# A hybrid encoder layer on eight cores: prior products in five visits over four banks, another load order at the start, and a last norm with its root woven in and two store queues

## The chip, the cores and the metric

The kernel runs on all 8 cores of one Trainium2 chip, one program for all. Each core computes 128 of the 1024 tokens and whatever of the earlier tokens these need; the cores do not talk to each other. The metric is the device time of the slowest core, in microseconds (us), as a median of runs.

## The reference

One post-norm layer: three parallel token mixers merged by gates, cross-attention into a memory, and a feed-forward part with a causal convolution. Cut to what matters:

```
z = x @ w_in + b_in            # q, k, v of two attentions, forget logits, SSM input su, gates
ya = forgetting_attention(fq, fk, fv, ff) @ w_fox_o
yb = glu(gelu(s5(su, ...)) @ w_ssm_glu)      # diagonal state space model
yc = chunk_attention(cq, ck, cv, rel_bias) @ w_ca_o
h  = (sig(g_fox) * ya + sig(g_ssm) * yb + sig(g_ca) * yc) @ w_o
x  = layer_norm(ALPHA * x + h)
x  = layer_norm(ALPHA * x + cross_attention(x, mem))
x  = layer_norm(ALPHA * x + conv_ffn(x))     # the last norm: rows of 1024 channels per token
```

The SSM input u = x @ w_su is needed for all tokens before a core's own, since the state at the core's first own token sums over them. This sum is not scanned: for each of 16 groups of states (t = 0 to 15) a table of decays TJ is multiplied with the 896 prior tokens' u, and VectorE reduces the products.

## The kernel before

Products in full precision are made in two ways: own tokens with plain float32 matmuls, everything that covers all tokens in three passes over rounded halves (XH, XL of x; WH, WL of the weights): ScalarE rounds the high part, VectorE subtracts to get the low part, TensorE multiplies high x high, high x low, low x high.

**Startup** (`pe_first`). x comes in 8 tiles of 128 channels (513 KB each, all 1026 tokens). SyncE's queue loads x tile k, then the 128 KB of weight slot 0 that belong to it, for k = 0 to 7. Slot 1 comes in two halves of 512 KB (`second`), each put behind the x tile that `SECOND_AFTER` names. For each tile TensorE makes three passes (line 593) over seven of the prior-token blocks, holding the sums in PSUM. The own-token products (`pe_own`, line 575) use both slots and the unrounded x; `OWN_ROUND` says before which tile's passes which own tiles are done, `OWN_LAST` which come at the end. Own tiles 0 to 3 need the first half of slot 1, tiles 4 to 7 the second. After that come the forget-gate product (line 605) and the second slot's prior blocks (line 622).

GpSimd waits for x tile `X_AHEAD`, loads the biases and thirteen small inputs in all, and then doubles angles seven times for the decay tables; VectorE uses these in `phases`, ends the tables with two multiplications into TT, and TensorE transposes TT (line 1688) in two batches of 16 behind the blocks that `TURN_AFTER` names; ScalarE copies each group of four from PSUM to TJ (line 1542).

**Blocks.** From there TensorE runs through a list of blocks, 24 matmuls each: keys (line 630) and values (line 622) of both attentions. ScalarE copies each out of PSUM banks 0 to 2. Between blocks stand visits to other work, by tables: the prior products of `G_AFTER` (line 669, `pe_prior`; four matmuls a tile, which the trace records as eight), each answered on VectorE by two multiplications (lines 682, 683) and two sums (line 687), then the start state, and from a fixed block on the scan (`SCAN_FIRST`), in which TensorE, VectorE and GpSimd hand each other tile after tile. A prior product of tile t may start when VectorE has used up tile t - 2, whose bank it takes.

**The end.** After the last down-projection VectorE forms the statistics of each token's row, centres four quarters of 256 channels (line 1293), makes 1 / sqrt from ScalarE's square root by a reciprocal and one Newton step on single columns (lines 1296 to 1300, each waiting for the one ahead of it), scales and shifts the four quarters (line 1303), and SyncE stores each when it is ready (line 1351).

Of the kernel before, what the change touches and what calls it, by code (L numbers as in the profile page):

```python
# [21 lines left out]
ALU = mybir.AluOpType  # L22
# [133 lines left out]
OUTER = 7  # L156
OWN_ROUND, OWN_LAST = {3: (0, 1), 5: (2, 3), 7: (4, 5)}, (6, 7)
SECOND_AFTER = (2, 5)
FF_BANK = 0
# [49 lines left out]
G_AFTER = {}  # L209
for _t, _b in enumerate([1, 1, 2, 2, 3, 3] + [4, 4, 5, 6, 7, 8, 9, 10, 10, 11]):  # L210
    G_AFTER.setdefault(FIRST[SLOT0["fk"] + 1] + _b, []).append(_t)
# [24 lines left out]
EXP_STEP, SIN_STEP, STEP_STEP = 3, 14, 21  # L236
X_AHEAD = 4
DOUBLED_STEPS = 7 * 6
# [30 lines left out]
def hybrid_layer(nc, xT, x_own, memT, w_slots, w_ff, b_ff, b_cols, su_bias, valid_u, valid_k, fox_halo_mask,  # L269
                 ca_mask, ca_halo_mask, halo_on, g_row, b_row, back_count, lam_re, lam_im, log_dt, b_re, b_im, c_re, c_im,  # L270
                 ssm_d, rel, rel_halo, conv, ln_cols, cum_scratch, out):
    with ExitStack() as ctx:
# [117 lines left out]
        def raw_piece(q):  # L390
# [46 lines left out]
        ln3 = {n: sem("ln3_" + n) for n in ("params", "turned", "copied", "stats", "step", "sqrt",  # L437
                                              "scaled", "shifted")}
        xa = {n: sem("xa_" + n) for n in ("s", "max", "nmax", "exp", "rsum", "p", "t", "copied",
                                          "halo_cols", "pv", "out")}  # L440
        conv_step, gelu_done = sem("conv_step"), sem("gelu_done")
        gained, up_rows = sem("ln1_gained"), sem("up_rows")
        out_stored = sem("out_stored")
# [215 lines left out]
        def pe_prior(pe, t):  # L659

            pe.wait_ge(tj_copied, TABLE_GROUPS)
            if t >= 2:
                pe.wait_ge(g_used, t - 1)
            pe.wait_ge(u_free, 2 * NPB)
            for c in range(2):
                for g in range(2):
                    j0 = (2 * t + c) * P + 64 * g
                    c0 = 32 * t + 16 * g
                    mm = pe.matmul(bank(4 + t % 2)[64 * g:64 * g + 64, c * 16 * NPB:(c + 1) * 16 * NPB],  # L669
                                   TJ[:, j0:j0 + 64], utok[:, :, c0:c0 + 16], start=True, stop=True)  # L670
            mm.then_inc(g_done, 1)

        def dve_prior(dve, t):

            g = bank(4 + t % 2)[:, 0:32 * NPB].rearrange("p (n c) -> p n c", c=16)
# [12 lines left out]
            rs.then_inc(g_used, 1)  # L688
# [423 lines left out]
        def act_up_rows(act, i):  # L1112

            m = STAGE_PAIRS["up"][i]
            wait_pair(act, m)
            act.activation(up_shift(i), pair_out(m, OWN + 2)[:, :, OWN:OWN + 2], ACT.Copy).then_inc(up_rows, 1)
            act.wait_ge(up_rows, 3 * i + 1)
            if i == 0:
                act.wait_ge(lns[1]["rstd"], 2)
            for f in range(2):  # L1120
                act.activation(ur[:, i % 2, f, :], LNT[:, 3 * OWN:4 * OWN], ACT.Identity,
                               bias=up_shift(i)[:, f, 0:1], scale=up_shift(i)[:, f, 1:2]).then_inc(up_rows, 1)

# [163 lines left out]
        def dve_rows(dve, chain):  # L1287
# [3 lines left out]
            dve.wait_ge(ln3["params"], 32)  # L1291
            for j in range(4):
                dve.scalar_tensor_tensor(quarter(YT, j), quarter(YT, j), stat(0), quarter(GROW, j), ALU.subtract,
                                         ALU.mult).then_inc(ln3["scaled"], 1)
            dve.wait_ge(ln3["sqrt"], 1)
            chain(dve.reciprocal(stat(4), stat(3)))
            chain(dve.tensor_tensor(stat(5), stat(4), stat(4), ALU.mult))
            chain(dve.tensor_tensor(stat(5), stat(5), stat(2), ALU.mult))
            chain(dve.tensor_scalar(stat(5), stat(5), -0.5, 1.5, ALU.mult, ALU.add))
            chain(dve.tensor_tensor(stat(4), stat(4), stat(5), ALU.mult))  # L1300
            for j in range(4):
                dve.wait_ge(ln3["scaled"], j + 1)
                dve.scalar_tensor_tensor(quarter(YT, j), quarter(YT, j), stat(4), quarter(BROW, j), ALU.mult,
                                         ALU.add).then_inc(ln3["shifted"], 1)

        def act_rows(act):
            act.wait_ge(ln3["step"], 1)
            act.activation(stat(3), stat(2), ACT.Sqrt).then_inc(ln3["sqrt"], 1)

        block = ctx.enter_context(nc.Block())  # L1310
# [3 lines left out]
        def _(sp_):  # L1314
# [27 lines left out]
            for n in range(2, N_SLOTS):  # L1342
# [5 lines left out]
                load(n)  # L1348
            for j in range(4):
                sp_.wait_ge(ln3["shifted"], j + 1)  # L1350
# [436 lines left out]
        def _(dve):  # L1787
# [321 lines left out]
            for i, m in enumerate(STAGE_PAIRS["up"]):  # L2109
# [5 lines left out]
                if i < UNSCALED:  # L2115
# [6 lines left out]
                    chain(TT(both, ps, rstd, ALU.mult))  # L2122
                    dve.wait_ge(up_rows, 3 * i + 3)
                    chain(TT(both, both, ur[:, i % 2], ALU.add))
# [126 lines left out]
```

## Time and profile before

| | us |
|---|---|
| median of 3 runs | 597.76 (596.83 to 600.48) |
| the profiled execution | 598.07 |
| span of its slowest core, core 2 | 596.3 |
| spans of the eight cores | 592.1 to 596.3 |
| TensorE busy | 580.2 (97% of the span) |
| VectorE, ScalarE, GpSimd busy | 328.5, 203.2, 113.9 |

The span runs from the first to the last instruction of a core. Starts and lengths below are from one execution. Ends of matmuls are modelled, so the start of the next group tells more than the length of one. In the order of time a bracket such as [1.96 <-ACT XH L1496] is the engine's idle time in front of that row and what ended it.

### The profile page before, as it was taken

To read this page: it belongs to the slowest core of one execution; us is meant where nothing else is said; L and a number is where in the kernel's file an instruction comes from. 1 tells how busy PE (TensorE), PEld (TensorE's weight loads), DVE (VectorE), ACT (ScalarE), POOL (GpSimd) and SP (SyncE) were. 2 spreads that over 40 slices of the span, in tenths; PEclk is the share of its full clock that TensorE was granted. 3 is DMA by queue.
4 is the path that set the end of the run, shared out by engine and by line. 5 is a ranking of instruction groups with operands and counts; after the bars stand their busy time and mean duration, and the time that the engine had idled before them with its cause. 6 is when DMAs were issued, how large, how long until landed. Compare 5 with 4: busy or idle time off the path is not lost.

```text
span 596.3 us, 11831 instructions; the slowest of 8 cores (592.1 to 596.3 us)
## 1 busy us (share of the span) xinstructions
PE 580.2 (97%) x4903; PEld 547.4 (92%) x4903; DVE 328.5 (55%) x850; ACT 203.2 (34%) x408; POOL 113.9 (19%) x233
## 2 busy tenths in 40 slices
PE   8899999999999999999999999999999999999994
PEld 7899988799999999987888999999999999999994
DVE  2569993364888871023651725543613177546894
ACT  2536404221222211234552545150424163114660
POOL 2387000000055573402312530000101000000000
PEclk9899999999999999999999999999999999999998
DMA  7924211010012325699996864999785999999201
GB/s 203 245 55 136 73 71 70 2 71 1 4 69 71 108 76 146 164 325 314 305 340 219 269 201 161 306 334 337 254 263 158 232 342 351 315 293 302 77 2 36
DMA packets 19830, 108.82 MB, mean 183 GB/s; under 512 B 3376, under 2 KB 4944, under 8 KB 8768
## 3 DMA queue, kind: packets, MB, share of 16 engines
q1 hardware_dynamic: 15584, 97.07, 50.0%
q0 software_dynamic: 3616, 10.93, 7.1%
q8 instruction: 39, 0.64, 0.4%
q14 instruction: 15, 0.12, 0.1%
q10 hardware_dynamic: 576, 0.06, 0.1%
HBM read 107.49 MB, written 0.56 MB: 181 GB/s over the span
## 4 chain that ended last, share of the span: by engine, by line
PE 82%; DVE 6%; POOL 5%; DMA 2%; issue 2%; ACT 1%; SPq 1%; DVEq 0%; POOLq 0%
PE PS L539 32%; PE PS L622 12%; PE PS L1752 8%; PE PS L630 8%; PE PS L1236 5%; PE PS L556 2%; PE PS L593 2%; DMA RAW<-in_w_slots 2%; PE PS L848 2%; PE PS L862 2%; DVE YG L752 2%; PE PS L669 1%; PE PS L910 1%; POOL HHX L796 1%; POOL HHX L797 1%
## 5 line engine op out<-in xcount | busy, mean ns | idle before, releaser
L622 PE MATMUL PS<-WH,XH 128*128 128x256 f32 x280 | 80.0, 286 | 0.0
L539 PE MATMUL PS<-XF,RAW 128*128 128x130 f32 (+1 forms) x704 | 79.0, 275 | 0.0
L539 PEld LDWEIGHTS PS<-XF,RAW 128*128 128x128 f32 x704 | 78.9, 191 | 0.0
L622 PE MATMUL PS<-WL,XH 128*128 128x256 f32 x280 | 78.5, 280 | 0.0
L622 PE MATMUL PS<-WH,XL 128*128 128x256 f32 x280 | 78.5, 280 | 0.0
L539 PE MATMUL PS<-XRES,RAW 128*128 128x130 f32 x512 | 60.0, 276 | 0.0
L539 PEld LDWEIGHTS PS<-XRES,RAW 128*128 128x128 f32 x512 | 58.3, 190 | 1.2 <-issue 1.0
L622 PEld LDWEIGHTS PS<-WH,XH 128*128 128x128 f32 x280 | 52.7, 188 | 2.4 <-issue 0.6
L622 PEld LDWEIGHTS PS<-WL,XH 128*128 128x128 f32 x280 | 52.8, 188 | 0.0
L622 PEld LDWEIGHTS PS<-WH,XL 128*128 128x128 f32 x280 | 52.7, 188 | 0.0
L630 PE MATMUL PS<-XH,WH 128*128 128x512 f32 (+1 forms) x128 | 46.7, 365 | 0.0
L630 PE MATMUL PS<-XH,WL 128*128 128x512 f32 (+1 forms) x128 | 46.0, 359 | 0.0
L630 PE MATMUL PS<-XL,WH 128*128 128x512 f32 (+1 forms) x128 | 46.0, 359 | 0.0
L956 DVE CUSTOM_DVE_ANT_0 SB<-PS,MB 128x1024 f32<-128x1024 f32 (+1 forms) x16 | 16.4, 1025 | 32.6 <-PE PS L848 17.2
L518 DVE TENSOR_TENSOR WKL<-RAW,WKH 128x1024 fp32r<-128x1024 f32 x16 | 18.9, 1221 | 20.5 <-ACT WKH L511 20.5
L785 POOL TENSOR_TENSOR YG<-T 128x130 f32<-128x130 f32 x16 | 7.5, 467 | 111.8 <-DVE T L737 111.7
L630 PEld LDWEIGHTS PS<-XH,WH 128*128 128x128 f32 x128 | 24.1, 188 | 3.6 <-issue 0.4
L630 PEld LDWEIGHTS PS<-XH,WL 128*128 128x128 f32 x128 | 24.1, 188 | 2.9
L630 PEld LDWEIGHTS PS<-XL,WH 128*128 128x128 f32 x128 | 24.1, 188 | 2.7
L1274 DVE TENSOR_TENSOR WDL<-RAW,WDH 128x1024 fp32r<-128x1024 f32 (+1 forms) x24 | 25.8, 1129 | 0.0
L1236 PE MATMUL PS<-WDH,HPH 128*128 128x256 f32 x88 | 25.0, 284 | 0.0
L1236 PE MATMUL PS<-WDL,HPH 128*128 128x256 f32 x88 | 24.9, 283 | 0.0
(383 smaller groups left out, 1249.5 us busy)
## 6 DMA issues: line engine op xcount, KB each, us to landing
RAW<-in_w_slots SPq DMA_DIRECT2D x86, 1024.0 KB, 8.2
XRAW<-in_xT SPq DMA_DIRECT2D x8, 513.0 KB, 8.5
MB<-cum_scratch POOLq DMA_DIRECT2D x8, 512.0 KB, 15.3
MB<-in_rel POOLq DMA_DIRECT2D x8, 320.0 KB, 6.8
RAW<-in_w_slots SPq DMA_DIRECT2D x8, 128.0 KB, 13.4
RAW<-in_w_slots SPq DMA_DIRECT2D x2, 512.0 KB, 13.3
MRAW<-in_memT POOLq DMA_DIRECT2D x1, 1024.0 KB, 17.6
XRES<-in_x_own POOLq DMA_DIRECT2D x1, 520.0 KB, 9.6
```

The costliest lines, as they stand in the source:

```text
L518: dve.tensor_tensor(WKL[HOME[n]][:, c], RAWS[HOME[n]][:, c], WKH[i % 2][:, c].bitcast(F32), ALU.subtract).then_inc(mem_lo, 1)
L539: mm = pe.matmul(dst[:, f, t], w[:, c0:c0 + P], x[:, k, t], start=(k == 0), stop=(k == nk - 1))
L556: mm = pe.matmul(dst[:, f, :], w[:, c0:c0 + P], cg[:, k, :], start=(k == 0), stop=(k == KD - 1))
L593: mm = pe.matmul(bank(block_bank(b))[:, 0:256], x_[:, k, P * b:P * b + P], w0_slice(w_, k), start=(k == 0 and x_ is xh and w_ is wh), stop ...
L622: mm = pe.matmul(dst[:, 0:256], x_[:, k, p0:p0 + P], w_(q)[:, w], start=(k == 0 and x_ is xh and w_ is wh), stop=(k == KD - 1 and x_ is xl))
L630: mm = pe.matmul(dst[:, 0:n], w_(q)[:, w], x_[:, k, p0:p0 + n], start=(k == 0 and i == 0), stop=(k == KD - 1 and i == 2))
L752: sc = dve.tensor_tensor_scan(yg(m), decay, yg(m), SP[:, (21 + m) * ST + j:(21 + m) * ST + j + 1], ALU.mult, ALU.add)
L848: mm = pe.matmul(PS[:, c0:c0 + w], q[r, p, HALO:OWN], keys[r, p, k0 + c:k0 + c + w], start=True, stop=(kind != "fox" or not last))
L956: dve.tensor_tensor_reduce(prob_tile(u)[:, 0:n], PS[:, c0:c0 + n], bias, 1.0, LOWEST, ALU.add, ALU.max, MX[:, b:b + 1]).then_inc(s_sum, 1)
L1236: mm = pe.matmul(dst, hp_tile(x, k), w, start=(k == 0 and i == 0), stop=(k == FF_TILES - 1 and i == 2))
L1274: dve.tensor_tensor(WDL[HOME[q // 2]][:, c0:c0 + w], raw_piece(q)[:, 0:w], WDH[d % WD_RING][:, 0:w].bitcast(F32), ALU.subtract).then_inc(w ...
L1752: mm = pe.matmul(dst[:, f, :], a, b, start=(k == 0 and t == 0), stop=(k == KD - 1 and t == 2))
```

## The change

Five edits in one:

- `SECOND_AFTER`: the halves of slot 1 are loaded behind x tiles 4 and 7 instead of 2 and 5. The own-token products come in two visits: tiles 0 to 3 before x tile 5's passes, 4 to 7 at the end; before, there were four visits of two.
- `X_AHEAD`: GpSimd waits for x tile 5 instead of 4.
- Prior products: four PSUM banks (4 to 7) instead of two, so tile t waits for tile t - 4; `G_AFTER` puts them behind five blocks (2, 3, 5, 7, 9, with 4, 3, 3, 3, 3 tiles) instead of eleven (1 to 11).
- The last norm: one centring step stands before each of the four small steps of the root, which were five; the Newton step takes its factor -1/2 into the squaring and 3/2 into the last product.
- Stores of quarters 1 and 3 are issued by ScalarE, 0 and 2 by SyncE. Two counters are merged into one, with no other wait.

```diff
-OWN_ROUND, OWN_LAST = {3: (0, 1), 5: (2, 3), 7: (4, 5)}, (6, 7)
-SECOND_AFTER = (2, 5)
+OWN_ROUND, OWN_LAST = {5: (0, 1, 2, 3)}, (4, 5, 6, 7)
+SECOND_AFTER = (4, 7)
...
-for _t, _b in enumerate([1, 1, 2, 2, 3, 3] + [4, 4, 5, 6, 7, 8, 9, 10, 10, 11]):
+for _t, _b in enumerate([2, 2, 2, 2, 3, 3, 3, 5, 5, 5, 7, 7, 7, 9, 9, 9]):
...
-X_AHEAD = 4
+X_AHEAD = 5
...
 def pe_prior(pe, t):
-            if t >= 2:
-                pe.wait_ge(g_used, t - 1)
+            if t >= 4:
+                pe.wait_ge(g_used, t - 3)
...
-                    mm = pe.matmul(bank(4 + t % 2)[...
+                    mm = pe.matmul(bank(4 + t % 4)[...
...
 def dve_rows(dve, chain):
-            for j in range(4):
-                dve.scalar_tensor_tensor(quarter(YT, j), quarter(YT, j), stat(0), quarter(GROW, j), ALU.subtract,
+            centre(3)
             dve.wait_ge(ln3["sqrt"], 1)
-            chain(dve.reciprocal(stat(4), stat(3)))
-            chain(dve.tensor_tensor(stat(5), stat(4), stat(4), ALU.mult))
-            chain(dve.tensor_tensor(stat(5), stat(5), stat(2), ALU.mult))
-            chain(dve.tensor_scalar(stat(5), stat(5), -0.5, 1.5, ALU.mult, ALU.add))
-            chain(dve.tensor_tensor(stat(4), stat(4), stat(5), ALU.mult))
+            root(dve.reciprocal(stat(4), stat(3)))
+            centre(0)
+            dve.wait_ge(ln3["root"], steps)
+            root(dve.scalar_tensor_tensor(stat(5), stat(4), -0.5, stat(4), ALU.mult, ALU.mult))
+            centre(1)
+            dve.wait_ge(ln3["root"], steps)
+            root(dve.tensor_tensor(stat(5), stat(5), stat(2), ALU.mult))
+            centre(2)
+            dve.wait_ge(ln3["root"], steps)
+            root(dve.scalar_tensor_tensor(stat(6), stat(5), 1.5, stat(4), ALU.add, ALU.mult))
+            dve.wait_ge(ln3["root"], steps)
...
 def act_rows(act):
+            for j in (1, 3):
+                act.wait_ge(ln3["shifted"], j + 1)
+                act.dma_start(out[:, j * 256:(j + 1) * 256], quarter(YT, j)).then_inc(out_stored, 16)
...
-            for j in range(4):
+            for j in (0, 2):
                 sp_.wait_ge(ln3["shifted"], j + 1)
```

SyncE's queue in the startup, before, from x tile 2 to x tile 4. XRAW is x, RAW0 slot 0, RAW1 slot 1 (1024 columns are one half of it).

```order
L1336 DMA XRAW_58<-in_xT 128x1026
L1338 DMA RAW0_104<-in_w_slots 128x256
L1341 DMA RAW1_105<-in_w_slots 128x1024
L1336 DMA XRAW_58<-in_xT 128x1026
L1338 DMA RAW0_104<-in_w_slots 128x256
L1336 DMA XRAW_58<-in_xT 128x1026
```

The same queue now, from x tile 3 to x tile 5.

```order
L1355 DMA XRAW_58<-in_xT 128x1026
L1357 DMA RAW0_104<-in_w_slots 128x256
L1355 DMA XRAW_58<-in_xT 128x1026
L1357 DMA RAW0_104<-in_w_slots 128x256
L1360 DMA RAW1_105<-in_w_slots 128x1024
L1355 DMA XRAW_58<-in_xT 128x1026
```

The first half of slot 1 has moved behind two more x tiles; the second likewise, from behind tile 5 to behind tile 7, the queue's end in the startup.

TensorE behind key block 1, before: the second batch of transposes, directly behind it the first two tiles' products (8 matmuls), then key block 2.

```order
L1688 MATMUL PS<-IDN_75,TT_59 128x128 x16
L669 MATMUL PS<-UTOK_68,TJ_62 64x112 x8
L630 MATMUL PS<-XH_49,WH_51 128x512
L630 MATMUL PS<-XL_50,WH_51 128x512
L630 MATMUL PS<-XH_49,WL_52 128x512
```

The same place now: the end of the first key block ahead of the second batch, and key block 2 behind it.

```order
L630 MATMUL PS<-XH_49,WL_52 128x512
L1707 MATMUL PS<-IDN_75,TT_59 128x128 x16
L630 MATMUL PS<-XH_49,WH_51 128x512
L630 MATMUL PS<-XL_50,WH_51 128x512
L630 MATMUL PS<-XH_49,WL_52 128x512
```

The products no longer stand behind the transposes; the next visit, of 16 matmuls for four tiles, comes behind all 24 of key block 2.

VectorE at the end, now, from the variance on; before, the four steps on YT and GROW stood together ahead of the reciprocal.

```order
L1290 TENSOR_SCALAR STATS<-STATS 128x1
L1301 SCALAR_TENSOR_TENSOR YT<-YT,STATS,GROW 128x256
L1306 RECIPROCAL STATS<-STATS 128x1
L1301 SCALAR_TENSOR_TENSOR YT<-YT,STATS,GROW 128x256
L1309 SCALAR_TENSOR_TENSOR STATS<-STATS 128x1
L1301 SCALAR_TENSOR_TENSOR YT<-YT,STATS,GROW 128x256
L1312 TENSOR_TENSOR STATS<-STATS 128x1
L1301 SCALAR_TENSOR_TENSOR YT<-YT,STATS,GROW 128x256
L1315 SCALAR_TENSOR_TENSOR STATS<-STATS 128x1
```

Each small step now has a quarter's centring between it and the one that it depends on, save the last, whose result the four shifts behind it need.

## Rows read from the trace of the kernel before

**Rows 1.** Spans of the cores: us from first to last instruction, granted clock of TensorE.

```profile
core 2: 596.3 us, clock 0.994
core 3: 595.8 us, clock 0.992
```

**Rows 2.** The chain that ended last, core 2: start us, us, what; end of the startup.

```profile
31.36 4.97 PE PS L593 x42
36.34 1.79 PE PS L575 x16
...
42.39 3.59 PE PS L605 x64
```

**Rows 3.** Order of time on ScalarE, core 2: rounding x tiles 3, 4 and 7.

```profile
21.40 0.42 ACT L1495 ACTIVATE WH<-RAW 128x256 fp32r<-128x256 f32 x1 [4.93 <-DMA RAW<-in_w_slots]
...
23.77 0.42 ACT L1495 ACTIVATE WH<-RAW 128x256 fp32r<-128x256 f32 x1 [1.01 <-DMA RAW<-in_w_slots]
...
32.59 0.42 ACT L1495 ACTIVATE WH<-RAW 128x256 fp32r<-128x256 f32 x1 [1.16 <-DMA RAW<-in_w_slots]
```

**Rows 4.** Order of time on TensorE, core 2: own pair, x tile 3, x tile 4.

```profile
18.90 1.95 PE L575 MATMUL PS<-XRAW,RAW 128*128 128x130 f32 x16
22.82 1.81 PE L593 MATMUL PS<-WH,XH 128*128 128x256 f32 x7 [1.96 <-ACT XH L1496]
...
26.93 0.99 PE L593 MATMUL PS<-WH,XH 128*128 128x256 f32 x7
```

**Rows 5.** Order of time on TensorE, core 3: x tile 1, forget-gate product.

```profile
15.33 1.08 PE L593 MATMUL PS<-WH,XH 128*128 128x256 f32 x7 [3.44 <-ACT XH L1496]
...
41.62 2.58 PE L605 MATMUL PS<-XRAW,WF 128*32 128x256 f32 x44
```

**Rows 6.** Busy by window, core 2: PE, PEld, DVE, ACT, POOL, clock, DMA share, GB/s.

```profile
24.00:26.00 2.00, 2.00 (x11) 2.00 (x11) 1.83 (x8) 1.98 (x3) 1.96 (x3) 0.50 0.78 255
```

**Rows 7.** Order of time on TensorE, core 2: both batches of transposes.

```profile
94.73 1.91 PE L1688 MATMUL PS<-IDN,TT 128*128 128x128 f32 x16
96.39 0.47 PE L630 MATMUL PS<-XH,WH 128*128 128x512 f32 x1
...
102.06 1.91 PE L1688 MATMUL PS<-IDN,TT 128*128 128x128 f32 x16
104.81 0.99 PE L669 MATMUL PS<-UTOK,TJ 128*64 128x112 f32 x16 [0.84 <-ACT TJ L1542]
```

**Rows 8.** The chain again: visits of two tiles and one, blocks with and without.

```profile
111.58 0.92 PE PS L669 x16
...
126.19 0.53 PE PS L669 x8
126.72 3.03 PE PS L622 x24
...
148.47 14.31 PE PS L622 x120
```

**Rows 9.** Order of time on VectorE, core 2: first use of the angles, two prior tiles.

```profile
64.94 0.07 DVE L1917 MEMSET VT<- 128x16 f32 x1
...
105.46 0.39 DVE L682 TENSOR_TENSOR GT<-PS,BBC 128x224 f32<-128x224 f32 x1 [10.21 <-PE PS L669]
...
106.97 0.39 DVE L682 TENSOR_TENSOR GT<-PS,BBC 128x224 f32<-128x224 f32 x1
```

**Rows 10.** Order of time on GpSimd, core 2: last step of the angle doubling.

```profile
58.01 0.23 POOL L1408 TENSOR_TENSOR PRM<-PRM,DT 128x16 f32<-128x16 f32 x1
```

**Rows 11.** Order of time at the end, core 2.

```profile
589.64 1.66 DVE L1293 SCALAR_TENSOR_TENSOR YT<-YT,STATS,GROW 128x256 f32<-128x256 f32 x4
...
591.22 0.16 DVE L1296 RECIPROCAL STATS<-STATS 128x1 f32<-128x1 f32 x1
...
592.18 1.67 DVE L1303 SCALAR_TENSOR_TENSOR YT<-YT,STATS,BROW 128x256 f32<-128x256 f32 x4
592.70 1.80 SPq L1351 DMA_DIRECT2D out_dram<-YT  x4
```

More of the change, by code:

```diff
@@ L437, in hybrid_layer @@
         ln3 = {n: sem("ln3_" + n) for n in ("params", "turned", "copied", "stats", "step", "sqrt",
-                                              "scaled", "shifted")}
+                                              "scaled", "root", "shifted")}
         xa = {n: sem("xa_" + n) for n in ("s", "max", "nmax", "exp", "rsum", "p", "t", "copied",
@@ L441, in hybrid_layer @@
         conv_step, gelu_done = sem("conv_step"), sem("gelu_done")
-        gained, up_rows = sem("ln1_gained"), sem("up_rows")
+        gained = sem("ln1_gained_and_up_rows")
         out_stored = sem("out_stored")
@@ L668, in pe_prior @@
                     c0 = 32 * t + 16 * g
-                    mm = pe.matmul(bank(4 + t % 2)[64 * g:64 * g + 64, c * 16 * NPB:(c + 1) * 16 * NPB],
+                    mm = pe.matmul(bank(4 + t % 4)[64 * g:64 * g + 64, c * 16 * NPB:(c + 1) * 16 * NPB],
                                    TJ[:, j0:j0 + 64], utok[:, :, c0:c0 + 16], start=True, stop=True)
@@ L673, in dve_prior @@
         def dve_prior(dve, t):
-            g = bank(4 + t % 2)[:, 0:32 * NPB].rearrange("p (n c) -> p n c", c=16)
+            g = bank(4 + t % 4)[:, 0:32 * NPB].rearrange("p (n c) -> p n c", c=16)
             b = lambda c: BBC[:, c * 256 + 16 * t:c * 256 + 16 * t + 16].unsqueeze(1).to_broadcast(
@@ L1115, in act_up_rows @@
             wait_pair(act, m)
-            act.activation(up_shift(i), pair_out(m, OWN + 2)[:, :, OWN:OWN + 2], ACT.Copy).then_inc(up_rows, 1)
-            act.wait_ge(up_rows, 3 * i + 1)
+            act.activation(up_shift(i), pair_out(m, OWN + 2)[:, :, OWN:OWN + 2], ACT.Copy).then_inc(gained, 1)
+            act.wait_ge(gained, 4 + 3 * i + 1)
             if i == 0:
@@ L1121, in act_up_rows @@
                 act.activation(ur[:, i % 2, f, :], LNT[:, 3 * OWN:4 * OWN], ACT.Identity,
-                               bias=up_shift(i)[:, f, 0:1], scale=up_shift(i)[:, f, 1:2]).then_inc(up_rows, 1)
+                               bias=up_shift(i)[:, f, 0:1], scale=up_shift(i)[:, f, 1:2]).then_inc(gained, 1)
         ptx = v4(PTX, 2, 2, OWN)
@@ L1291, in dve_rows, with root, centre @@
             dve.wait_ge(ln3["params"], 32)
-            for j in range(4):
+            steps = 0
+            def root(ins):
+                nonlocal steps
+                steps += 1
+                ins.then_inc(ln3["root"], 1)
+            def centre(j):
                 dve.scalar_tensor_tensor(quarter(YT, j), quarter(YT, j), stat(0), quarter(GROW, j), ALU.subtract,
                                          ALU.mult).then_inc(ln3["scaled"], 1)
+            centre(3)
             dve.wait_ge(ln3["sqrt"], 1)
-            chain(dve.reciprocal(stat(4), stat(3)))
-            chain(dve.tensor_tensor(stat(5), stat(4), stat(4), ALU.mult))
-            chain(dve.tensor_tensor(stat(5), stat(5), stat(2), ALU.mult))
-            chain(dve.tensor_scalar(stat(5), stat(5), -0.5, 1.5, ALU.mult, ALU.add))
-            chain(dve.tensor_tensor(stat(4), stat(4), stat(5), ALU.mult))
+            root(dve.reciprocal(stat(4), stat(3)))
[9 more added lines that the diff above has]
+            dve.wait_ge(ln3["root"], steps)
             for j in range(4):
-                dve.wait_ge(ln3["scaled"], j + 1)
-                dve.scalar_tensor_tensor(quarter(YT, j), quarter(YT, j), stat(4), quarter(BROW, j), ALU.mult,
+                dve.wait_ge(ln3["scaled"], 1 if j == 3 else j + 2)
+                dve.scalar_tensor_tensor(quarter(YT, j), quarter(YT, j), stat(6), quarter(BROW, j), ALU.mult,
                                          ALU.add).then_inc(ln3["shifted"], 1)
@@ L2122, in _ @@
                     chain(TT(both, ps, rstd, ALU.mult))
-                    dve.wait_ge(up_rows, 3 * i + 3)
+                    dve.wait_ge(gained, 4 + 3 * i + 3)
                     chain(TT(both, both, ur[:, i % 2], ALU.add))
```

## The prediction

> **What bounds the kernel now.** I read the page first: TensorE is busy nearly throughout, so the question at every place is whether it waits there or spends time on more than its products. Next the cores: core 2 is the slowest with 596.3 us [rows 1], and the metric is the slowest core. Then TensorE's order of time on several cores. The startup ends when TensorE begins the forget-gate product (line 605): at 42.39 us on core 2 [rows 2] and 41.62 on core 3 [rows 5]. What is left of the span is 553.9 us on core 2 and 554.2 on core 3 [rows 1]; so all that sets the cores apart lies in the startup, where x arrives, and whatever the slowest core saves there or later on TensorE's path comes off the end one for one. The profiled execution took 598.07 us, 1.8 more than its span and 0.3 more than the median of the runs shown (597.76). I sum against 598.07 and take 0.3 off at the end. With three runs from 596.83 to 600.48, 1% (6.0 us) is about what a measurement of this kernel can tell from no change.
>
> **Startup: second slot behind x tiles 4 and 7, own-token products in two visits.** One x tile costs TensorE 4.97 / 2 = 2.48 us in its three passes, one own-token visit over two tiles 1.79, that is 0.90 a tile [rows 2]. On core 2 TensorE is done with x tile 2 and its first own pair at 20.85, and stands for 1.96 us until tile 3 [rows 4], which ScalarE could start to round only when it had landed, at 21.40 [rows 3]; from there to TensorE it is 1.42. In front of tile 3 in SP's queue stand the first 512 KB of slot 1. The change moves them behind tile 4. Tile 4 follows tile 3 by 2.37 us [rows 3] with 641 KB (513 of x, 128 of weights), 270 KB/us, so 512 KB are worth 1.9 to 2.0 us: tile 3 can be multiplied at about 20.8 instead of 22.82. But the own pair that filled 18.90 to 20.85 now comes later too. From 20.8 TensorE has five tiles (12.4) and eight own tiles (7.2) ahead: it ends at 40.4 if it never waits again. Tile 4 would be ready at 23.77 - 2.0 + 1.42 = 23.2, and tile 3 ends at 23.3; tile 5 lands no later than now, and TensorE comes to it only at 29.3; the second half of slot 1 is wanted at 36.8. Tile 7 has landed by 32.59 in the kernel before [rows 3], with all 6.1 MB of x and first two slots, so the same bytes in another order are there by then, 4 us early. That cover also hides the parameter loads of GpSimd, which now start one tile later and run beside x tiles 6 and 7.
>
> That is core 2: 2.0 us. The slowest core is another matter. Core 3 lost its time before tile 1 (a gap of 3.44 us [rows 5]), in front of every transfer that the change reorders, and has no gap after that: TensorE is the bound from 15.33 on, the same products in another order. It ends at 41.6 now and at 41.5 after, two changes of loop fewer. So the slowest core goes from 42.39 to about 41.5: **0.85 us**. Ends: 0.4 (core 2 keeps its clock loss, next sentence, and ends at 42.0) and 2 to 3 where a run's slowest core is one that starves at tile 3 or later.
>
> The clock bears on this: behind the 1.96 us gap the granted clock of core 2 stood at 0.50 in 24 to 26 us [rows 6], the 1.2 GHz level, and tile 3 took 4.1 us (22.82 to 26.93, where tile 4 begins [rows 4]) instead of 2.5, 1.6 lost. The new order leaves a gap of 2.0 us bare at the same place, from 18.8 to 20.8. The Trainium skill (TensorE: Matmul & The Clock Gate, the section on HAM oscillation) says that waits for data between groups of matmuls let the clock fall, each at the price of a slow restart, and advises to keep all of a row's products in front of the wait; by that rule core 2 pays 1.6 again and the startup gains 0.4 instead of 0.85. I keep 0.85, which core 3 sets, and let 0.4 be the end of the forecast's own range.
>
> **Prior products in five visits, over four banks.** Two terms. First, the stall: the second batch of table transposes starts at 102.06 and the first products at 104.81 [rows 7], 2.75 us, where the first batch, with a block behind it, took 96.39 - 94.73 = 1.66. The other 1.09 is TensorE waiting for ScalarE to copy the last tables. Now a whole key block (102.06 - 96.39 = 5.67 us) stands between, and its bank was emptied before; the copies were done 2.75 us after the transposes began and now have 7.3. So 1.09 goes and nothing takes its place.
> Second, the visits. A block of 24 matmuls takes 14.31 / 5 = 2.86 us without a visit beside it, and 3.03 with [rows 8]. A visit of one tile takes 0.53, of two 0.92: 0.385 a tile and 0.145 for the visit; with the 0.17 that the block loses, a visit costs 0.31 beyond its tiles. Eleven visits become five, sixteen tiles stay: 6 x 0.31 = 1.86. Ends: if the cost goes by tiles alone, 0.9 (only the 0.145); if larger visits also save on their inner seams, 2.1.
> What could be late next is VectorE: it needs 106.97 - 105.46 = 1.51 us a tile [rows 9]. Visit 2 needs tiles 0 to 2 consumed: 4.9 us after visit 1 began, and it comes 7.3 after (four tiles 1.7, a key block 5.6). Later visits bring three tiles (4.5) each 7.4 us (two blocks and 1.3), so VectorE keeps up, its weight split included. The start state comes after block 9 instead of block 11, earlier against the scan, which TensorE starts at a fixed block: no gain, no wait. **Sum 2.95 us**, all of it on TensorE's path.
>
> **GpSimd's start.** Waiting for tile 5 instead of 4 (and slot 1's first half between them) puts its thirteen loads and the angle doubling 2.4 us later (tile 5 lands where it did, 641 KB behind the old tile 4). It ends at 58.24 now, and VectorE first needs it at 64.94 [rows 9, 10]: 6.7 us of cover, of which the delay takes 2.4 and VectorE's earlier arrival 2 at most. I cost it at nothing; without the cover it would cost its excess only after VectorE's own lead over the transposes is used up.
>
> **The tail.** Before, four centring steps start at 589.64, five chained single-column steps at 591.22, the shifts at 592.18 [rows 11]: 0.96 for the five. Now four small steps stand between the centring steps; each hides its latency under the next quarter, which costs its issue (about 0.1), and the last one, which nothing covers, 0.19. Shifts start at 589.64 + 1.58 + 3 x 0.1 + 0.19 = 591.7: 0.48 saved (0.2 if each small step still costs 0.19, 0.58 at best). The stores: SP issues four in 1.80 from 592.70, so the last at 592.70 + 1.35 = 594.05, while the last shift ends at 592.18 + 1.67 = 593.85; with two queues it leaves at once: 0.2. **0.65 us** (0.3 to 0.8). The merged counter and the rest of the diff cost nothing: same instructions, same waits.
>
> **Sum:** 0.85 + 2.95 + 0.65 = 4.45, so 593.6 in the profiled execution and **593.3** as a median.
>
> **The rivals.**
> (a) The startup gains more: the slowest core of the median run is one that starves at tile 3 or later, as core 2 here. Then 2 to 3 us instead of 0.85: 591.2 to 592.2. For it: the slowest core of this profile is such a core; against: core 3 is 0.8 behind with another cause.
> (b) The startup does not do what it says: tile 3 arrives no earlier, since what holds it is not the half slot but the memory that eight cores read at once. Then core 2 has a bare gap of 3.8 us, 1.8 more than the own pair left, and ends at 44; or the clock costs it the gain. Startup 0 to 1.6 worse, total 2.0 to 3.6: 594.2 to 595.8. For it: no stretch of the profile shows the x stream without the half slot in it; against: the rate behind tile 3 was no lower than 270 KB/us with all cores loading.
> (c) A visit's fixed cost stays, its seams being those between products of one visit: 1.86 becomes 0 to 0.9, total 2.6 to 3.5, about 594.8.
> (d) Slower than before: the second half of slot 1, now last in the queue and beside GpSimd's loads, lands late, and TensorE stands in front of the last own visit, with the half clock behind it. To eat the other 3.6 us the startup must end behind 46 us, so this half would have to land after 42; by the row it is there by about 33 [rows 3]. It decides from 9 us of lateness on: 598 or more.
>
> **How the numbers follow.** Forecast (startup 0.4 to 1.3) 47%; (a) 20%; (b) 23%; (c) 7%; (d) 3%. The forecast's own ends are 592.6 and 594.4. Around each case stands the scatter of starts, of which three runs show 3.7 us, so about 0.7 on a median. The range goes from the far end of (a) less most of this scatter to the slow end of (b) with a little of it: 590.6 to 596.0; it leaves out (d) and medians beyond the scatter, between 1 and 2 in 10. More than 1% faster needs over 6.0 us: half of (a) and a little of the scatter, 0.13. More than 1% slower is (d) alone: 0.03. Within 1%: 0.84.
>
> **What would show it.** Core for core: span less the start of the forget-gate product should be near 550.4 instead of 554.0; that is the sharpest test. No wait of TensorE for the table copies, five visits of 1.7 and 1.3 us, blocks at 2.86 between them. ScalarE's tile 3 of core 2 type cores some 2 us earlier, tile 5 where it was, cores with a gap before tile 1 unchanged. Shifts start 0.5 us sooner after the bn aggregate, and stores alternate between two queues. I am wrong if VectorE is late for a visit, if the bare gap brings the half clock on most cores, or if the span outside the startup moves by less than 3 us.

## The result, and the profile after

After the change: 592.12 us median of four runs (591.23 to 613.29; in the slowest of these the cores of one die ran at a lower granted clock, and comparisons leave such runs out, here and below), before 598.22 (596.83 to 600.48). The ratio is 0.9905, 95% interval 0.9884 to 0.9925: 4.5 to 6.9 us faster. The prediction had 593.3 and 4.45 us, just under the low end of that interval. The profiled execution took 591.23 us, its slowest core 589.4.

I read three intervals, whose borders are on TensorE the forget-gate product, the first table transposes and the first matmul of the scan, and then VectorE's last step at line 1282, the first one behind the last product.

The slowest core (us from first to last instruction, granted clock of TensorE), answering to [rows 1]:

```profile
core 4: 589.4 us, clock 0.998
```

The chain that ended last, core 4 (start us, us, what), answering to [rows 2, 8]:

```profile
21.35 2.75 PE PS L593 x21
24.11 3.57 PE PS L575 x32
...
39.32 3.59 PE PS L605 x64
...
91.82 1.75 PE PS L1707 x16
93.57 5.58 PE PS L630 x24
99.15 1.75 PE PS L1707 x16
100.90 5.58 PE PS L630 x24
106.48 1.68 PE PS L669 x32
108.17 5.79 PE PS L630 x24
113.95 1.30 PE PS L669 x24
115.25 5.84 PE PS L622 x48
...
136.69 19.95 PE PS L622 x168
156.64 0.69 PE PS L706 x16
```

**The middle.** From the first transposes to the scan's first product (line 706) it is 156.64 - 91.82 = 64.82 us; before, the same two rows stand at 94.89 and 162.77, 67.88. That is 3.06 saved. The chain of before (core 2) around its second batch of transposes, and its ends:

```profile
94.89 1.75 PE PS L1688 x16
...
102.22 0.45 PE PS L1688 x4
102.69 2.07 ACT TJ L1542 x4
104.81 0.99 PE PS L669 x16
...
162.77 0.69 PE PS L706 x16
```

From the second batch to the first product it was 104.81 - 102.22 = 2.59 us there, where a batch takes 1.75: the wait for the table copies was 0.84 us, as the bracket of [rows 7] says too. It is gone; there are five visits of 1.68 and 1.30 us, and no product waits for a bank. The other 2.22 us come with the six visits fewer, 0.37 each. The stretches on both sides kept their lengths: forget-gate product to transposes 52.50 us in both kernels, scan to line 1282 425.59 before and 425.62 after.

ScalarE's order of time on core 2, the rounding of x tiles 3, 4, 5 and 7 (in brackets idle time before), answering to [rows 3]:

```profile
15.21 0.42 ACT L1514 ACTIVATE WH<-RAW 128x256 fp32r<-128x256 f32 x1 [1.97 <-DMA RAW<-in_w_slots]
...
17.42 0.42 ACT L1514 ACTIVATE WH<-RAW 128x256 fp32r<-128x256 f32 x1 [0.84 <-DMA RAW<-in_w_slots]
...
24.09 0.42 ACT L1514 ACTIVATE WH<-RAW 128x256 fp32r<-128x256 f32 x1 [3.67 <-DMA RAW<-in_w_slots]
...
27.56 0.40 ACT L1514 ACTIVATE WH<-RAW 128x256 fp32r<-128x256 f32 x1
```

**The startup.** Tile 3 is rounded at 15.21 instead of 21.40, tile 4 at 17.42 instead of 23.77, tile 7 at 27.56 instead of 32.59. Over the eight cores the means are 14.8 after 19.8 for tile 3, 18.3 after 22.2 for tile 4 and 27.7 after 32.2 for tile 7. Not all of this is the change: tiles 1 and 2, which stand ahead of every transfer that moved, were rounded at 10.3 and 12.3 instead of 11.9 and 14.4. From tile 2 to tile 3 it is 2.5 us instead of 5.4, so 2.9 of the 5.0 us of tile 3 lie where the half slot was taken out, and 2.1 came with an earlier stream. Tile 7 on this core no longer waits for data at all. And where I foresaw a bare gap of 2.0 us before tile 3, TensorE's gaps are 1.4 us at most. TensorE on the same core, tile 6 (first and second pass):

```profile
28.11 0.98 PE L593 MATMUL PS<-WH,XH 128*128 128x256 f32 x7
29.94 1.09 PE L593 MATMUL PS<-WL,XH 128*128 128x256 f32 x7 [0.85 <-DVE WL L1873]
```

VectorE on that core:

```profile
28.33 1.23 DVE L464 TENSOR_TENSOR WL<-RAW,WH 128x1024 fp32r<-128x1024 f32 x1
29.47 0.42 DVE L1873 TENSOR_TENSOR WL<-RAW,WH 128x256 fp32r<-128x256 f32 x1
```

This wait is new, and I had not foreseen it: VectorE first makes the low part of a later weight pair (line 464, 1.23 us) and only then tile 6's (line 1873), for which TensorE stands. Five of the eight cores show it, 0.4 to 0.85 us each. The largest gap for data that core 4 has left is 1.03 us ahead of tile 4; its windows (PE, PEld, DVE, ACT, POOL busy, granted clock, DMA share, GB/s):

```profile
20.00:24.00 4.00, 2.97 (x25) 2.76 (x24) 1.66 (x2) 2.90 (x5) 0.00 (x0) 1.00 0.98 257
24.00:28.00 4.00, 4.00 (x38) 4.00 (x38) 1.80 (x4) 2.81 (x5) 2.54 (x4) 1.00 0.96 350
```

The clock stays at the full level, where [rows 6] had 0.50. The forget-gate product starts at 36.7 to 39.3 us on the eight cores, before at 38.2 to 42.4 [rows 2, 5]: 3.1 less on the slowest, 1.9 less in the mean (40.3 to 38.4).

VectorE on core 4, the first use of the angles and, later, two prior tiles, answering to [rows 9]:

```profile
60.67 0.07 DVE L1936 MEMSET VT<- 128x16 f32 x1
...
63.41 0.19 DVE L1950 TENSOR_TENSOR DBL<-VT,PRM 128x16 f32<-128x16 f32 x1 [2.64 <-POOL PRM L1427]
...
107.06 0.39 DVE L682 TENSOR_TENSOR GT<-PS,BBC 128x224 f32<-128x224 f32 x1 [13.46 <-PE PS L669]
...
108.57 0.39 DVE L682 TENSOR_TENSOR GT<-PS,BBC 128x224 f32<-128x224 f32 x1
```

GpSimd's last doubling step now stands at 62.90 and 63.08 (core 4), where core 2 had it at 58.01 [rows 10], and VectorE waits 2.64 us for it. TensorE's 52.50 us are unchanged, so this cost nothing yet, but the cover is used up. It was never 6.7 us on every core: in before, GpSimd's last step stands between 53.5 and 63.8 us on the eight cores, and VectorE already waited 0.51 us for it on two of them (0 and 5). In after it waits on all eight, 0.51 to 2.64 us.

The end on core 4 in order of time, answering to [rows 11]:

```profile
583.55 0.48 DVE L1301 SCALAR_TENSOR_TENSOR YT<-YT,STATS,GROW 128x256 f32<-128x256 f32 x1
583.94 0.16 DVE L1306 RECIPROCAL STATS<-STATS 128x1 f32<-128x1 f32 x1
...
585.33 0.15 DVE L1315 SCALAR_TENSOR_TENSOR STATS<-STATS 128x1 f32<-128x1 f32 x1
585.51 1.67 DVE L1319 SCALAR_TENSOR_TENSOR YT<-YT,STATS,BROW 128x256 f32<-128x256 f32 x4
586.03 1.14 SPq L1370 DMA_DIRECT2D out_dram<-YT  x2
586.43 1.14 ACTq L1327 DMA_DIRECT2D out_dram<-YT  x2
```

**The tail.** First centring step to first shift: 585.51 - 583.55 = 1.96 us, before 592.18 - 589.64 = 2.54 [rows 11], 0.58 less. Shifts to end: 589.4 - 585.51 = 3.89 instead of 4.12, 0.23 less. Together 0.8.

### The profile page after: what moved, and what is told of

The parts are those of the page before. It is cut to its first block, busy times and chain, and to the rows that moved or that the text cites. A ratio compares the mean times of both kernels' runs of the same rounds, so it can differ in the third digit from the quotient of the medians.

```text
span 589.4 us, 11830 instructions; the slowest of 8 cores (586.9 to 589.4 us)
## 1 busy us (share of the span) xinstructions
PE 577.0 (98%) x4903; PEld 545.7 (93%) x4903; DVE 327.2 (56%) x849; ACT 203.2 (34%) x408; POOL 117.8 (20%) x233
## 4 chain that ended last, share of the span: by engine, by line
PE 82%; DVE 6%; POOL 5%; issue 2%; DMA 2%; SPq 1%; ACT 1%; DVEq 0%; POOLq 0%
PE PS L539 32%; PE PS L622 12%; PE PS L1771 8%; PE PS L630 8%; PE PS L1236 5%; PE PS L556 2%; PE PS L848 2%; PE PS L862 2%; DVE YG L752 2%; DMA RAW<-in_w_slots 2%; PE PS L593 2%; PE PS L910 1%; PE PS L575 1%; PE PS L669 1%; POOL HHX L796 1%
```

## The experiments

The split of the pair of traces is thus 3.06 + 0.80 + 3.1. The first two have the same rest on every core: span less start of the forget-gate product was 553.9 to 554.2 before and 550.0 to 550.7 after. The third is the slowest of eight starts in one execution each. So the experiments ask two things: what the startup is worth in more executions, and which of its parts does it. The theories: **A**, the order of the half slots gains (the step of the prediction); **B**, GpSimd's later parameter loads gain, which I had costed at nothing; **C**, the 3.1 us are mostly the luck of one execution.

Three chips ran them (none of them need be the one of the first pair), so each kernel is set against the runs of before on its own chip (596.55, 596.67 and 597.57 us). For every kernel I take the rest (span less forget-gate start, mean of the profiled execution's cores; for before, that of the first pair) and subtract it from the spans of its timed executions. That gives an estimate of the start of the forget-gate product, in us: for the slowest core the median of the executions, for the mean core their mean. Before has 32, 15 and 13 executions on the three chips, start_only and xahead_only 11, xahead4 and old_loads 9, mid_only and start_pair 8, after_again and tail_only 5, split_late and mid_tail 4, ten_visits 3 and two_banks only 2.

```
kernel         chip  median  ratio to before  95% interval      rest   start: slowest / mean core
before          1    596.55                                     554.0   40.7 / 38.7
start_only      1    597.26   1.0020          1.0006 - 1.0034   554.1   41.3 / 39.1
xahead_only     1    595.49   0.9983          0.9969 - 0.9997   554.1   39.6 / 37.7
mid_only        1    593.01   0.9940          0.9915 - 0.9965   551.0   40.2 / 38.3
tail_only       1    595.63   0.9988          0.9962 - 1.0013   553.2   40.5 / 38.1
before          2    596.67                                     554.0   40.8 / 38.8
after_again     2    591.53   0.9921          0.9900 - 0.9942   550.2   39.4 / 38.3
split_late      2    591.04   0.9912          0.9895 - 0.9928   550.5   38.7 / 37.7
xahead4         2    593.31   0.9946          0.9926 - 0.9965   550.1   41.4 / 39.4
old_loads       2    594.41   0.9964          0.9950 - 0.9977   550.3   42.3 / 39.8
before          3    597.57                                     554.0   41.7 / 39.5
mid_tail        3    593.63   0.9925          0.9896 - 0.9955   550.2   41.6 / 39.4
start_pair      3    595.96   0.9973          0.9959 - 0.9986   554.1   40.0 / 38.7
two_banks       3    603.08   1.0086          1.0062 - 1.0110   559.3   41.9 / 39.3
ten_visits      3    595.11   0.9951          0.9925 - 0.9977   551.9   41.4 / 39.1
```

### The parts of the change alone, in the kernel before

**start_only**: load order and own-token visits.

```diff
-OWN_ROUND, OWN_LAST = {3: (0, 1), 5: (2, 3), 7: (4, 5)}, (6, 7)
-SECOND_AFTER = (2, 5)
+OWN_ROUND, OWN_LAST = {5: (0, 1, 2, 3)}, (4, 5, 6, 7)
+SECOND_AFTER = (4, 7)
```

> The kernel before with the load order and the two own-token visits alone; GpSimd still waits for x tile 4. Theory A (the reordered half slots do it all): the slowest core's startup ends 2.5 to 3 us earlier than before, at about 39.5, tile 3 lands 4 to 5 us earlier, and the time falls by about 2.5 us. Rival B (GpSimd's later parameter loads are what frees the x stream): tiles 6 and 7 land where they did, around 29 and 32 us, and the startup gains under 1.5 us. Rival C (the earlier tile 1 and 2 of the changed kernel were luck of one execution): tiles 1 and 2 land at 11.9 and 14.5 on average, as before.

Measured 1.0020: slower by 0.4 to 2.0 us. Tile 3 is early (15.56 on core 4), but tiles 6 and 7 are rounded only at 27.91 and 32.31 there, after waits for data of 1.3 and 3.0 us, and TensorE stands for 0.8 and 1.3 us. Theory A alone falls. In the mean of the cores tile 3 is 2.1 us behind tile 2 (before: 5.4), so the half slot is out of its way; what follows is what fails.

**xahead_only**: `X_AHEAD = 4` becomes 5 in the kernel before.

> The kernel before with GpSimd waiting for x tile 5 instead of 4, nothing else. Theory A: no difference in time (within 0.5 us), since tiles 3 and 4, which set the gap, land before GpSimd's loads begin; tiles 6 and 7 may land 1 to 3 us earlier, which TensorE does not use. Rival B: 1 us or more faster, because loads of few bytes a row take their share from x tiles 5 to 7.

Measured 0.9983, 0.2 to 1.8 us faster. So the term that I had put at nothing is worth about 1 us by itself.

**mid_only**: the list of visits, four banks instead of two, and the wait that goes with them.

```diff
-[1, 1, 2, 2, 3, 3] + [4, 4, 5, 6, 7, 8, 9, 10, 10, 11]
+[2, 2, 2, 2, 3, 3, 3, 5, 5, 5, 7, 7, 7, 9, 9, 9]
-            if t >= 2:
-                pe.wait_ge(g_used, t - 1)
+            if t >= 4:
+                pe.wait_ge(g_used, t - 3)
-mm = pe.matmul(bank(4 + t % 2)
+mm = pe.matmul(bank(4 + t % 4)
```

> The kernel before with the prior products in five visits over four banks alone. Both theories: from the first table transposes to the first scan product 64.8 us instead of 67.9, span less start of the forget-gate product 551.0 instead of 554.0 on every core, the time about 3 us lower. If the visits need the earlier startup to work, less than 2.5.

The rest is 551.0 instead of 554.0, and transposes to scan take 159.75 - 94.94 = 64.81 us: the middle's 3.06 us, found alone.

**tail_only**: the woven root and the second store queue.

```diff
+            root(dve.reciprocal(stat(4), stat(3)))
+            centre(0)
+            dve.wait_ge(ln3["root"], steps)
...
-            for j in range(4):
+            for j in (0, 2):
                 sp_.wait_ge(ln3["shifted"], j + 1)
```

> The kernel before with the last norm woven and the two store queues alone. Span less start of the forget-gate product 553.2 instead of 554.0 on every core: shifts 0.57 us earlier behind the last product, end of stores another 0.2. A rival has the gain of 0.8 depend on nothing else either, but puts 0.5 or more of it on the queues.

The timing alone can't tell it (0.9962 to 1.0013), but the rest does: 553.2 on all eight cores (553.1 to 553.4), 0.8 less than before's.

### The startup's parts, taken out of the kernel after

**after_again** is the changed kernel itself, as a base line on that chip.

> The kernel after, unchanged, as the base line of its own three variants on one chip. If the profiled startups of the first pair were typical, the slowest core's forget-gate start is near 39.3 and the kernel is 0.9905 of before again (about 5.7 us faster). If a part of the 3.1 us of the startup was the luck of one execution of before (42.4 on its slowest core), the ratio is that of the parts alone: about 3.1 (middle) + 0.8 (tail) + 1 (GpSimd's later loads), less what the load order costs, so 4.5 to 5 us, 0.992.

0.9921, 5.1 us (3.5 to 6.0): the median is that of the second of the two readings, though the interval does not shut out the first. The slowest start goes from 40.8 to 39.4 us, 1.4 instead of 3.1.

**xahead4**: `X_AHEAD = 5` becomes 4 in the kernel after.

> After, with GpSimd's parameter loads waiting for x tile 4 again instead of x tile 5. Theory B (those loads take a share of the DMA engines from the x tiles; the later start is what gains in the startup): the time goes up by 1 to 3 us, and x tiles 6 and 7 are rounded 2 us or more later. Theory A (the order of the half slots is what gains, my prediction's step): no change within 0.5 us.

1.8 us more than after_again, and executions hardly overlap (592.18 to 595.46 against 590.54 to 592.73). ScalarE on core 4, tiles 5, 6 and 7:

```profile
24.90 0.42 ACT L1514 ACTIVATE WH<-RAW 128x256 fp32r<-128x256 f32 x1 [3.06 <-DMA RAW<-in_w_slots]
...
30.59 0.42 ACT L1514 ACTIVATE WH<-RAW 128x256 fp32r<-128x256 f32 x1 [3.37 <-DMA RAW<-in_w_slots]
33.83 0.42 ACT L1514 ACTIVATE WH<-RAW 128x256 fp32r<-128x256 f32 x1 [1.87 <-DMA RAW<-in_w_slots]
```

Tile 5 comes as in after, tiles 6 and 7 at 30.59 and 33.83 instead of 27.41 and 28.67. GpSimd's thirteen loads are 0.95 MB. The page of the trace gives the largest of them 7.6 us from issue to landing here and 4.2 in after: they run beside tiles 6 and 7 in one case, mostly behind them in the other. Against after_again, on the same chip, tiles 6 and 7 are 1.1 and 3.1 us later in the mean of the eight cores, while tiles 3 to 5 are 0.7 to 1.3 us earlier, so core 4 is a strong case. The Trainium skill (DMA: Bandwidth & Descriptors, Issuing engines are not separate DMA queues) says that transfers started by any engine run on the same 16 DMA engines and interleave; the delay of tiles 6 and 7 agrees with that.

**old_loads**: `SECOND_AFTER = (2, 5)` in the kernel after; the own-token products stay in two visits.

> After, with the second slot's halves behind x tiles 2 and 5 again (the own-token products stay in two visits). Theory A: x tile 3 is rounded 2 to 5 us later, and the time goes up by 1 to 3 us. Theory B (later loads of GpSimd alone are the gain): no change within 0.5 us, or 0.5 to 1 us faster, as the load order by itself was 0.8 us slower in the kernel before; x tile 3 is late and x tiles 6 and 7 are early.

2.9 us slower than after_again, no overlap of executions (593.61 to 595.48). TensorE's order of time on core 3, end of tile 2 and start of tile 3, and a window of it:

```profile
17.72 0.99 PE L593 MATMUL PS<-WH,XL 128*128 128x256 f32 x7
21.70 1.86 PE L593 MATMUL PS<-WH,XH 128*128 128x256 f32 x7 [2.99 <-ACT XH L1515]
23.36 1.70 PE L593 MATMUL PS<-WL,XH 128*128 128x256 f32 x7
```

```profile
20.00:24.00 4.00, 2.30 (x11) 2.30 (x11) 2.58 (x8) 3.25 (x5) 0.00 (x0) 0.70 0.96 306
```

Here is the bare gap that the prediction feared: 2.99 us, then a granted clock of 0.70 over the window, and passes of 1.86 and 1.70 us instead of 1.1 and 1.0. Core 4 has the same (2.72 us, then 0.50), but core 2 with a gap of 2.98 us and core 7 with one of 2.37 kept 1.00: such a gap can cost the clock and need not. Its forget-gate product starts at 42.95. So the two visits need the new load order (without it this gap opens), and the new load order needs the later parameter loads (without them tiles 6 and 7 are late).

**mid_tail**: the kernel after with its whole startup as before. **start_pair**: the kernel before with the whole startup of after.

```diff
 start_pair, in the kernel before (mid_tail is the reverse, in the kernel after)
-OWN_ROUND, OWN_LAST = {3: (0, 1), 5: (2, 3), 7: (4, 5)}, (6, 7)
-SECOND_AFTER = (2, 5)
-X_AHEAD = 4
+OWN_ROUND, OWN_LAST = {5: (0, 1, 2, 3)}, (4, 5, 6, 7)
+SECOND_AFTER = (4, 7)
+X_AHEAD = 5
```

> After with its startup put back as it was before: second slot's halves behind x tiles 2 and 5, own-token products in three visits and behind tile 7, GpSimd's loads behind x tile 4. What is left is the middle (3.06 us in the traces) and the tail (0.80). If the parts add up, it is 3.9 us faster than before (0.9935), and the whole startup is worth 1.3 us: after's 5.14 us on the previous chip less 3.9. Rival: the 3.1 us that the first pair of traces shows in the startup is typical; then this kernel is only 2 us faster than before (0.9965).

> The kernel before with the startup of after alone (load order, two visits, GpSimd's loads behind x tile 5). By themselves the load order cost 0.7 us and the later loads gained 1.1 us. If they simply add, this is 0.3 to 0.4 us faster than before. If they need each other (with the half slots late, x tiles 6 and 7 are what ends the startup, and these are what GpSimd's loads slow), it is 1.3 to 2.5 us faster, 0.9958 to 0.998.

mid_tail is 0.9925, 3.9 us faster, as the sum of the two traced terms says; the rival (0.9965) lies outside its interval. start_pair is 0.9973, 1.6 us faster (0.8 to 2.5). Load order and parameter loads alone add up to 0.6 us slower and 1.1 faster; together they give 1.6. They hasten the mean core by 0.8 us (39.5 to 38.7) and the slowest by 1.7 (41.7 to 40.0): it is 2.2 us behind the mean in before and 1.3 in start_pair; 2.0 and 1.1 for before and after_again.

### The wait that the change brought

**split_late**: VectorE's line 464 moved from behind tile 5 to behind tile 7, in the kernel after.

```diff
                 elif k == 5:
                     first_step()
-                    split_lo(dve, 2)
+            split_lo(dve, 2)
             dve.wait_ge(sub_loaded, 32)
```

> After, with VectorE's split of the scan's third pair of tables (L464, 1.23 us) moved from behind x tile 5 to behind x tile 7. Theory P: VectorE's write of WL for x tile 6 is what TensorE's transposes wait for on five of eight cores (0.45 to 0.85 us), and with the wait gone the forget gate starts 0.5 to 1.0 us earlier on those cores and the time is 0.3 to 0.9 us less than after's. Theory Q: the wait is covered, since x tiles 6 and 7 have not landed much before on the slowest cores (4, where x tile 6 came at 27.4), or the 1.23 us come back behind tile 7: no change within 0.3 us.

The wait for VectorE is gone on all eight cores. TensorE on core 3, tile 6's first two passes, with nothing in brackets now:

```profile
28.28 0.99 PE L593 MATMUL PS<-WH,XH 128*128 128x256 f32 x7
29.11 0.99 PE L593 MATMUL PS<-WL,XH 128*128 128x256 f32 x7
```

The slowest start goes from 39.4 to 38.7, but only 0.5 us of it reaches the time, and the intervals overlap, so this version is best by its median and not shown to be faster than after. The rest is 0.3 longer in exchange (550.5 after 550.2), and part of that can be seen from the forget-gate product to the tail's first step (line 1282): 581.86 - 38.92 = 542.94 us on core 6, which starts last, and 580.26 - 36.90 = 543.36 on core 3, which starts among the first (and 582.26 - 39.25 = 543.01 on core 4 of after). TensorE's waits on core 3 have a line that core 6 has not (us in total, times, longest):

```profile
PE PS L1707 <- DVE TT L1962: 0.2, 1, 0.2
```

TensorE waits 0.2 us there for VectorE's tables, and VectorE has waited 3.24 us for GpSimd's doubling: the cover that I counted on has run out on this core. Core 0 shows the same wait of 0.2 us; core 4, which starts first of all (36.69), does not. The other 0.2 us of the 0.4 are not traced to a wait.

### The price of a visit and of a bank

**ten_visits**: the kernel after with `[2, 2, 2, 3, 3, 3] + [4, 4, 5, 6, 7, 8, 9, 10, 10, 11]`.

> After with the same sixteen prior tiles in ten visits instead of five, still in four banks. The step of the prediction, 0.31 us of TensorE's time for each visit: five more visits cost 1.5 us, a visit of one tile takes about 0.54 us in the chain where five visits take 0.16 us each beyond 0.38 a tile, which would make it 0.8 us. Rival: the price of a visit is only in the waits for a bank, and those are gone with four banks: no change.

```profile
121.26 3.03 PE PS L622 x24
124.29 0.53 PE PS L669 x8
124.82 3.03 PE PS L622 x24
```

The chain has no waits and yet takes 157.31 - 90.72 = 66.59 us from transposes to scan, 1.77 more than after: 0.35 for each of five visits. The rest is 551.9, 1.7 more. The price is real and not a matter of banks. (The whole kernel's time, 0.9951 with an interval of 0.9925 to 0.9977 from three executions, is too coarse to tell it from after's.)

**two_banks**: five visits, but two banks as before.

```diff
-            if t >= 4:
-                pe.wait_ge(g_used, t - 3)
+            if t >= 2:
+                pe.wait_ge(g_used, t - 1)
-mm = pe.matmul(bank(4 + t % 4)
+mm = pe.matmul(bank(4 + t % 2)
```

> After with the prior products of its five visits in two banks, each waiting for the reading of the tile two back. Theory: the third tile of a visit finds its bank unread until VectorE has taken the first (0.39 and 0.38 us after its product), the fourth until it has taken the second, 1.51 us later: about 1.5 us in the visit of four and 0.4 in each of three, 3.1 us in all, so the five visits without the four banks would bring nothing (0.9975 of before). Rival: the waits are hidden behind the next visit's start: no change beside after.

The chain of core 4 ("issue" is time in which the profile shows no releaser; here TensorE stands between two products of one visit), and a window of it:

```profile
107.80 0.92 PE PS L669 x16
108.71 1.17 issue
109.88 0.60 PE PS L669 x8
110.49 0.90 issue
111.39 0.64 PE PS L669 x8
112.03 7.26 PE PS L630 x24
```

```profile
112.00:114.00 2.00, 2.00 (x6) 1.61 (x6) 1.83 (x7) 0.00 (x0) 0.00 (x0) 0.50 0.06 12
```

The same block behind the same visit in the chain of core 3:

```profile
111.61 5.79 PE PS L630 x24
```

The rest rises by 9.1 us in the mean of the cores, three times what I expected. Three things: a bank comes free with the last of VectorE's four steps on a tile (1.51 us) and not after the first two, so the third tile waits 1.17 in every visit: 5 x 1.17 + 0.90 = 6.75. Each wait also breaks the run of products, 0.22 in a visit of three (0.92 + 0.60 against 1.30) and 0.48 in the visit of four, 1.4 in all. And on this core the granted clock stood at 0.50 after the two waits of the first visit, so the next block took 7.26 instead of 5.79, 1.5. The sum is 9.6, and the chain of core 4 has 9.6 (167.55 - 93.14 = 74.41 against 64.82). The third part is not on every core: all eight have the two waits of 1.17 and 0.90 us, but only cores 0, 1, 4, 5 and 7 fell to about 0.50, with blocks of 6.79 to 7.33; cores 2, 3 and 6 stayed at 1.00 and took 5.79. The direction of my theory held, its size did not. In this kernel the four banks are what lets the visits be few: with two, the same five visits are 5.5 us slower than before.

## Why the prediction was right, and where it was not

- **That the rest falls from 554.0 to about 550.4:** right, 550.1 to 550.3 in the five profiled kernels that differ only in the startup. Middle 3.06 against 2.95, tail 0.8 against 0.65. But the middle's near hit is two misses that offset each other, as the next two points say.
- **The stall of 1.09 us and nothing in its place:** right in kind, no wait for table copies or banks, and VectorE kept up. Its size was 0.84: I subtracted 1.66 from 2.75, and 1.66 is a distance to the start of a block's row, not the length of a batch; the chain has 1.75 for the batch and 2.59 with the wait.
- **A visit costs 0.31, six fewer 1.86:** the term was too small; ten_visits gives 0.35 a visit, the pair of traces 2.22 us for six. The reading from blocks with and without a visit was sound, but it took the price of a visit beside a value block for all of them.
- **The tail:** the woven steps save 0.58, my best end. The four centring steps now start 0.46 us apart (583.55 to 584.93, 1.38 for three), before about 0.39 (1.66 less one duration of 0.48, by three), so a covered step costs 0.07 and not 0.1. The stretch of the shifts and stores gave 0.23 against 0.2; I put this to the second store queue, which no run has alone.
- **The startup at 0.85 on the slowest core:** this is the term whose reason failed, in two steps. The startup is worth 1.4 (after_again) to 1.6 us (start_pair, 0.8 to 2.5) by the medians, just above the forecast's own end of 1.3; the intervals do not shut out 0.85 itself. That the forecast of the time came out so near is in part luck: the edit that I counted on loses by itself, and an edit that I put at nothing carries the gain together with it. The 3.1 us of the traces, rival (a)'s size, are shown to be in part chance: mid_tail with the old startup was not 2 but 3.9 us faster, and in the first pair even tiles 1 and 2, which nothing in the change touches, came 1.5 and 2.1 us earlier. I had also read core 3 as free of any loss behind tile 1; its granted clock stood at 0.69 and 0.50 from 16 to 20 us, behind the gap of 3.44.
- **"That cover also hides the parameter loads of GpSimd"** and "I cost it at nothing": wrong. I asked only whether GpSimd would be late for VectorE, and not what its 0.95 MB do to the x tiles that they run beside. Moved alone they gave 1 us; left in place they took 1.8 us from the changed kernel, and with them the load order alone was a loss. xahead_only and xahead4 show it from both sides.
- **Tile 5 lands no earlier, tile 7 about where it was:** tile 5 nearly kept its place (25.2 before, 24.0 after in the mean of the cores), but tile 7 came 4.5 us earlier in the profiled pair, where the parameter loads mostly no longer ran beside it; some 2 us of that are the earlier stream.
- **"The slowest core is one that loses its time before tile 1":** this was one execution's order. In the timed runs the change takes the distance of the slowest core from the mean from about 2 us to about 1; at which tile their slowest cores starved was traced in one execution of each kernel only.
- **The bare gap of 2.0 us, and the clock behind it:** did not occur in after, since tile 3 came 5 us earlier and not 2: 2.9 of them between tiles 2 and 3, where the half slot had stood (estimated at 1.9 to 2.0 in the prediction), and 2.1 with tile 2. The Trainium skill (TensorE: Matmul & The Clock Gate, HAM oscillation) says that waits for data between groups of matmuls let the clock fall. This case agrees in part: the clock fell behind the gaps of cores 3 and 4 in old_loads and of five cores in two_banks, and stayed at 1.00 behind equal ones on core 2 of old_loads and cores 2, 3 and 6 of two_banks.
- **A step that I did not have:** tile 6's low part behind line 464 on VectorE. split_late puts it at 0.7 us of start and 0.5 of time by the medians, not clear of the scatter.
- **Rivals:** (b) would have been right for the load order alone, which by itself lost 0.7 us, for another reason (tiles 6 and 7, beside the parameter loads); (c) is out by ten_visits, (d) by the time.

## What to carry to other kernels

A load that is moved has two prices: whether its own reader gets it in time, and what it takes from the transfers that it runs beside; ask the second for every queue, GpSimd's small loads too. Where each core's startup depends on its luck with the memory, compare the interval behind the startup core by core, and judge the startup itself over many executions, by its slowest core. A visit between blocks cost TensorE about a third of a microsecond beyond its products here, and merging visits paid with four banks and lost with two.

## What the runs showed of the hardware that I had not expected

- 0.95 MB in thirteen loads from GpSimd, beside two x tiles of 641 KB each, put the tiles back by 3.2 and 5.2 us on core 4 (xahead4 against after), and by 1.1 and 3.1 in the mean of the cores against after_again. An estimate from the 257 to 350 GB/s of after's windows makes these bytes alone 2.7 to 3.7 us.
- Equal waits did not bring equal clocks. Two waits of 1.17 and 0.90 us, 0.6 us of products between them, were followed by a granted clock of about 0.50, the 1.2 GHz level, on five cores of two_banks and by 1.00 on three. Behind a gap of 2.99 us in old_loads it fell on core 3, behind 2.98 on core 2 it did not. No run here shows what decides. The single waits of 1.17 us later in core 4's chain of two_banks, with 7 us of work around them, and after's gaps of 1.0 to 1.4 us were followed by 1.00.
